# Three moves in VectorE's order: dt's chain in two steps, convolution taps before weight remainders, one norm group's scaling behind the last group's sum

**Trace summary.** The page is one execution under the profiler, slowest core; times in us unless marked ns, Lnnn a source line. Parts: engine busy times, 40 slices in busy tenths (PEclk is TensorE's granted clock), DMA queues, the critical chain, the costliest instruction groups (busy, mean ns, idle before and its releaser), DMA issues.

```text
span 746.6 us, 13671 instructions; the slowest of 8 cores (743.9 to 746.6 us)
## 1 busy us (share of the span) xinstructions
PE 734.6 (98%) x5469; PEld 725.2 (97%) x5469; DVE 424.3 (57%) x949; ACT 255.4 (34%) x456; POOL 158.7 (21%) x248
## 2 busy tenths in 40 slices
PE   8999999999999999999999999999999999999996
PEld 8999999999999999999999999999899999999996
DVE  4146973357978778788785213356712455653135
ACT  2333343365333333323324353255500333231032
POOL 1000110022533423324303015263000022220000
PEclk9999999999999999999999999999999999999998
DMA  8999891010010111110128776895677799888862
GB/s 243 326 313 319 261 291 59 29 58 29 30 57 29 32 54 29 43 44 29 56 71 237 174 209 182 247 300 173 205 239 233 224 325 315 270 257 250 285 205 106
DMA packets 41710, 127.63 MB, mean 171 GB/s; under 512 B 6544, under 2 KB 10416, under 8 KB 41520
## 3 DMA queue, kind: packets, MB, share of 16 engines
q1 hardware_dynamic: 40928, 124.95, 54.6%
q10 hardware_dynamic: 720, 1.82, 0.9%
HBM read 123.62 MB, written 3.13 MB: 170 GB/s over the span
## 4 chain that ended last, share of the span: by engine, by line
PE 93%; DVE 3%; ACT 1%; DMA 1%; issue 1%; SPq 0%; DVEq 0%; ACTq 0%
PE PS L675 53%; PE PS L642 29%; PE PS L767 3%; PE PS L758 2%; DMA w_raw<-in_w 1%; DVE conv L1353 1%; PE PS L692 1%; PE PS L873 1%; PE PS L870 1%; PE PS L860 0%; PE PS L801 0%; PE PS L844 0%; PE PS L843 0%; DVE yb_op L1691 0%; PE PS L835 0%
## 5 line engine op out<-in xcount | busy, mean ns | idle before, releaser
L675 PE MATMUL PS<-nf,w_raw 128*128 128x146 f32 (+3 forms) x1280 | 170.6, 293 | 0.0
L675 PEld LDWEIGHTS PS<-nf,w_raw 128*128 128x128 f32 x1280 | 166.6, 190 | 1.0 <-issue 0.5
L642 PE MATMUL PS<-p_hi,w_hi 128*128 128x348 f32 x504 | 110.7, 328 | 0.0
L1202 POOL COPY pre<-tab 128x3 f32<-128x3 f32 x24 | 71.6, 2985 | 169.2 <-DVE conv L1353 124.8
L642 PE MATMUL PS<-p_hi,w_lo 128*128 128x348 f32 x480 | 102.5, 322 | 0.0
L642 PE MATMUL PS<-p_lo,w_hi 128*128 128x348 f32 x480 | 102.3, 321 | 0.0
L675 PE MATMUL PS<-gh,w_raw 128*128 128x146 f32 (+1 forms) x736 | 92.0, 287 | 0.0
L675 PEld LDWEIGHTS PS<-gh,w_raw 128*128 128x128 f32 x736 | 91.8, 189 | 0.0
L1353 DVE SCALAR_TENSOR_TENSOR conv<-pre,tab,conv 128x522 f32<-128x522 f32 (+1 forms) x132 | 86.9, 721 | 5.5 <-ACT conv L1069 4.5
L642 PEld LDWEIGHTS PS<-p_hi,w_hi 128*128 128x128 f32 x504 | 83.6, 188 | 0.1
L642 PEld LDWEIGHTS PS<-p_lo,w_hi 128*128 128x128 f32 x480 | 81.1, 188 | 0.0
(11 more groups left out here) (289 smaller groups left out, 895.4 us busy)
## 6 DMA issues: line engine op xcount, KB each, us to landing
w_raw<-in_w SPq DMA_DIRECT2D x212, 512.0 KB, 5.5
xp<-in_xp SPq DMA_DIRECT2D x8, 449.0 KB, 14.6
w_raw<-in_w SPq DMA_DIRECT2D x8, 384.0 KB, 4.4
h_str<-in_hs ACTq DMA_DIRECT2D x1, 1024.0 KB, 9.2
e_main<-e_rows SPq DMA_DIRECT2D x2, 512.0 KB, 10.7
out_ssm<-h_str SPq DMA_DIRECT2D x4, 256.0 KB, 7.9
w_raw<-in_w SPq DMA_DIRECT2D x8, 128.0 KB, 2.8
out_ssm<-h_win SPq DMA_DIRECT2D x4, 256.0 KB, 9.4
```

Of the source, the lines that this page charges most:

```text
L642: last = pe.matmul(slot_p(n)[:, c, :], w, chunk(t, k, W, c * WC, (c + 1) * WC), start=k == 0 and z == 0, stop=k == KD - 1 and z == len(pai ...
L675: last = pe.matmul(slot(n), w_raw[q % NR][:, kk * P:(kk + 1) * P], operand(n, k), start=k == 0, stop=k == nk_all - 1)
L1202: pool.tensor_copy(pre[ci % 2][:, 0:XH], tab[:, TAB["st_xbc"] + ch * XH:TAB["st_xbc"] + (ch + 1) * XH]).then_inc(S("pre_st"), 1)
```

**Old kernel.**

| | before |
|---|---|
| median of 3 runs | 748.63 us |
| the profiled execution: time, span of its slowest core (0) | 748.63 us, 746.6 us |
| spans of the 8 cores | 743.9 to 746.6 us |
| PE, PEld, DVE, ACT, POOL busy in the span | 98%, 97%, 57%, 34%, 21% |
| TensorE clock granted, mean of core 0 | 0.994 of full speed |

**Computes.**

```python
xbc, new_mconv = causal_dwconv(proj(OFF_XBC, OFF_DT), st_mconv, L['ssm_conv_w'], L['ssm_conv_b'])   # 4 taps
xbc = jax.nn.silu(xbc)                                        # x (2048 channels), B and C (512 each)
dt = jax.nn.softplus(proj(OFF_DT, OFF_CF) + L['ssm_dt_bias'])
a = -jnp.exp(L['ssm_a_log'])
ys, new_ssm = ssd_scan(xs, dt, a, bm, cm, st_ssm)             # decays are sums of dt * a
ys = (ys + D * xs).reshape(bsz, t, SSM_INNER) * jax.nn.silu(z)
yg = ys.reshape(bsz, t, SSM_GROUPS, SSM_INNER // SSM_GROUPS)  # 4 norm groups
yg = yg * lax.rsqrt(jnp.mean(yg * yg, axis=-1, keepdims=True) + EPS)
y_b = (yg.reshape(bsz, t, SSM_INNER) * L['ssm_norm_g']) @ L['w_ssm_out']
```

**Patch.** Three places in the list. First, in a prefix unit the step `cT` (taps) now stands before the step `split` (rounding of weights and their remainder). Second, dt's step ends after the multiplication in L1531; the five DVE instructions behind it and POOL's sums become a step `dt_rest`, placed behind `B2`, after the taps and the remainder. Third, `S_go` of group 1 stands behind `S_gs` of group 3 instead of before it.

```diff
         place(n, 0, ("cE", ci))
+        place(n, 0, ("cT", ci))
         if n + 2 < U_POST:
             place(n, 0, ("split", n + 2))
-        place(n, 0, ("cT", ci))
+        if kind == "B" and m == 2:
+            place(n, 0, ("dt_rest",))
         place(n, 0, ("cS", ci))
...
-                    (("S_gs", 2), 49), (("S_go", 0), 49), (("S_g2", 3), 50), (("S_go", 1), 50), (("S_gn", 2), 51), (("S_gs", 3), 51), (("S_go", 2), 52),
+                    (("S_gs", 2), 49), (("S_go", 0), 49), (("S_g2", 3), 50), (("S_gn", 2), 51), (("S_gs", 3), 51), (("S_go", 1), 51), (("S_go", 2), 52),
...
-                elif kind == "dt_soft":
+                elif kind == "dt_rest":
 
                     pool.wait_ge(S("dt_tok"), 1)
...
                     own.mark(TT(dt_r[:, :], dt_r[:, :], dt_e[:, :], ALU.mult))
+                elif kind == "dt_rest":
+
                     own.do(STT(out=dt_l[:, :], in0=dt_p[:, :], scalar=0.0, in1=dt_l[:, :], op0=ALU.is_equal, op1=ALU.add))
```

**Effect.** The edit hardly moved the run time (-0.32%).

The changed kernel takes 746.54 us (median of 8 runs, 745.66 to 747.55), the kernel before in the same session 748.81 us (748.22 to 749.34). The ratio is 0.9968, 95% interval 0.9958 to 0.9977: 2.27 us faster at the medians. The profiled execution took 745.94 us, the span of its slowest core (6) is 744.1 us.

The account below looks back on a forecast made before the run. PE, busy 98% of the span, bounds the kernel, so only its pauses count: 1.50 + 0.27 + 0.55 = 2.32 us gained, less 0.22 at B1, takes 2.10 us off 748.63, giving 746.5 us (range 745.6 to 747.5, chance 0.70).

Parts of the forecast that it names:

- The three pauses: PE's late starts at XT 2 (1.50 us), XT 3 (0.27) and group 3's norm sum (0.55) all go: 2.32 us gained.
- The wait at B1: PE's new wait before B1, whose remainder now follows B0's taps: 0.22 us lost; bounds nothing to 4.99 us.
- XT 2: PE's transposes needing B2's SiLU, 1.50 us late behind DVE's order: stall goes whole, 2.1 us to spare.
- dt's chain behind the taps: DVE's dt chain end and POOL's sums come later, but PE asks at 170.5: 1.9 us to spare, no cost.
- XT 3: PE's transposes needing ACT's exp of the decays, 0.27 us late: exp 2.5 us earlier, PE 1.28, so 0.27 gained.
- The norm groups: PE's sum of group 3 no longer waits behind group 1's scaling: 0.55 us gained, 0.69 to spare at the root.
- Rival 1: Only XT 2 counts; XT 3's 0.27 us stay, the norm's 0.55 are given back: 747.4 us, chance 0.19.
- Rival 2: XT 2 is held by ACT, not DVE's order: 748.6 us, or 748.9 with B1's wait; chance 0.06.
- Rival 3: POOL's copy behind the taps runs ahead of B1's remainder and holds it 4.99 us: 751.5 us, chance 0.05.
- The other remainders: Remainders behind taps in all units but B1: some 3 to 4 us late, covered by PE's work, no cost.

Follow-up runs that it names:

- two-step kernel: Kernel before with only the second move: dt's five last DVE instructions and POOL's sums behind B2's taps; 746.62 us, ratio 0.9978.
- last two kernels: Changed kernel with B3's remainder before taps again: 746.43 us; kernel before with dt chain split, norm move, taps first behind B3 only: 745.49 us.

**Why the prediction was right, step by step.**

- **The three pauses.** All three went, as said, and the rows named as proof are gone or at 0.48. Their sizes, read from start to start, were right as far as they went: 2.32 us. They are worth 2.51, since the group behind a pause is late by 0.03 to 0.10 us more. A reader who sums pauses should compare the start of the row behind the waiting one too, or read the idle time of the weight loads: 1.63 + 0.36 + 0.60 = 2.59. The prediction also took the small idle times as agreeing with the warning of the Trainium skill ("Perfetto Trace Analysis", section "Identifying the Most-Contended Engine") about matmul busy time. They are small because a matmul's row runs over the start of the next (0.64 us long, 0.48 from start to start): the rows look longer here, not smaller, so the trace bears out the warning and not its reason.
- **The wait at B1.** 0.22 us said, 0.25 measured, 0.32 with the group behind it. The working holds term by term: taps at 121.52, remainder at 125.56, its end at 126.78, PE at 126.93, each 0.15 to 0.24 us ahead of the figure said, since this core stands 0.19 us nearer its start (126.20 instead of 126.39). The prediction had given 0.06 us for that last hand-over and it takes 0.15; its lower bound had asked for hand-overs 0.1 us shorter than those 0.06, which can't be. The two errors (0.19 too little gained, 0.10 too little lost) nearly cancel, which is luck: 2.10 us said, 2.19 by parts, 2.15 in the stage.
- **XT 2.** The mechanism was right, but the prediction took DVE to be free at 156.4, and it was free at 154.43. It held dt's chain in its place. In the trace the chain up to L1533 comes earlier by itself, since B1's taps are earlier by the same 2.08 us, and DVE has to wait for ACT. Hence 2.86 us to spare instead of 2.1. The prediction didn't see at all that each of the two prefix moves is enough for XT 2: the swap alone by this step, the chain in two steps alone because it takes some 2.3 us (3.47 less the remainder) from in front of the taps where 1.50 were needed.
- **dt's chain behind the taps.** `da_tok` was to end near 164 and POOL's sums by 168.6; they end at 163.16 and 165.32, PE asks at 170.33. The spare is 5.0 us instead of 1.9. The sums took 1.90 us instead of the 4.35 us that had been carried over from the earlier trace rows, because there DVE's taps ran beside them and here DVE does nothing between 163.16 and 167.80.
- **XT 3.** The exp ends at 174.90, 1.92 us before the transposes. It came 2.04 us nearer to the front against PE (from 0.12 us too late, 178.37 against 177.77 + 0.48 in the earlier trace rows), not the 1.23 of the working: the wait for `w_hi`, which also went, was left out of it. The two-step kernel shows that the swap is the cause: without it the exp still ends only 0.15 us before a late XT 3. The last two kernels show that it is the one behind B3.
- **The norm groups.** The root of group 3 ends at 532.57 and the state product starts at 533.17: 0.60 us to spare, 0.69 said. Rival 1 had put its chance on that spare; nothing was given back. The scaling of group 1 ends at 530.28, 1.91 us before that root starts.
- **Rival 2** fell with XT 2. **Rival 3** needed POOL's copy to hold B1's remainder. The remainder took 1.22 us beside it, as everywhere; POOL was the one held (next section).
- **The other remainders** cost nothing, as said: no prefix unit but B1 waits in the changed kernel, and the swap behind the x units alone moves no pause.

**What to carry to other kernels.**

Before moving a step behind another, list what each consumer has in front of it: of 18 remainders moved, 17 had a whole unit of PE's work to hide in and one didn't, and that one could have stayed where it was. Where two moves aim at one wait, run each alone; here either was enough, and one remainder swapped one unit earlier did the same through ACT and back. Check a sum of gains against one distance on the pacing engine between two fixed instructions: it told effects of 0.3 us apart that the medians could not.

**What the runs showed of the hardware.**

POOL's copy of three columns depends on what DVE does beside it. With nothing beside, it takes 0.19 us (127.98 in the kernel before). Released by the taps and beside DVE's 14 to 16 taps of `v`, it takes 4.36 to 4.99 us, as long as they do. In the changed kernel the remainder stands there instead, and the copy takes 1.12 us: it starts at 125.71 and ends at 126.83, 0.05 us behind the remainder. So POOL's busy time fell by 52.6 us without a change in its work, 49.9 of them in these 24 copies (71.6 to 21.7); PE waits for none of them. The Trainium skill, "SBUF — State Buffer", sections "SBUF: two separate sides" and "Who interferes with whom", has a DVE instruction with two SBUF inputs contend with a GpSimd one that reads SBUF, the first to start blocking the other for its whole instruction. For the one remainder (started 0.15 us ahead of the copy) the trace agrees; beside the row of taps the copy waited through all of them, not through one. A row of such instructions doesn't always hold POOL: in the x units of the changed kernel the taps of `v` follow the remainder without a gap (remainder 171.84 to 173.06, taps from 172.98), and the copy still ends at 173.11; and beside the six taps of `conv` POOL's six sums in the kernel before went on at the taps' own pace, from the second on 0.67 us from start to start, instead of 0.33 with nothing beside. What sets the difference isn't known.

The two paces of the x units, 13.80 and 13.83 us, were not expected either: in the kernels in which one transpose started 0.3 us late, half of the cores (28 of 56) ran the next 190 us at the slower pace.
